# Prologue with adaLN sums in PSUM, idle TensorE products and a reordered GpSimd queue; tail with the first token tile shared

**Profile.** The page is one execution under the profiler, slowest core; times in us unless marked ns, Lnnn a source line. Parts: engine busy times, 40 slices in busy tenths (PEclk is TensorE's granted clock), DMA queues, the critical chain, the costliest instruction groups (busy, mean ns, idle before and its releaser), DMA issues.

```text
span 2150.2 us, 27095 instructions
## 1 busy us (share of the span) xinstructions
PE 2098.3 (98%) x9499; PEld 1708.8 (79%) x9499; DVE 1174.3 (55%) x1898; ACT 1035.5 (48%) x1872; POOL 1406.9 (65%) x1769
## 2 busy tenths in 40 slices
PE   6999999999999999999999999999999999999996
PEld 5787778787888788888788888888778888888885
DVE  5698878675414454877532545587641444233224
ACT  3575356554515675364633656234552464333332
POOL 5987767765678787875557885564546776545453
PEclk9999999999999999999999999999999999999998
DMA  7644544533433354553233332332323232434332
GB/s 265 172 128 151 153 130 143 154 108 92 127 116 117 100 157 135 146 160 96 74 93 108 108 108 86 101 103 70 97 73 105 86 101 82 125 99 127 91 94 70
DMA packets 422164, 250.05 MB, mean 116 GB/s; under 512 B 49061, under 2 KB 393997, under 8 KB 422029
## 3 DMA queue, kind: packets, MB, share of 16 engines
q1 hardware_dynamic: 421162, 248.03, 38.8%
q10 hardware_dynamic: 867, 0.29, 0.1%
HBM read 242.71 MB, written 4.26 MB: 115 GB/s over the span
## 4 chain that ended last, share of the span: by engine, by line
PE 86%; POOL 5%; DVE 3%; ACT 3%; issue 1%; DMA 1%; SPq 0%; DVEq 0%; ACTq 0%; POOLq 0%
PE fg L802 27%; PE fg L804 27%; PE fg L803 27%; POOL w_lo L1717 3%; PE bank_s L880 1%; POOL ada_acc L1788 1%; DVE first_acc L1318 1%; ACT ada L1172 1%; PE bank_t L902 1%; DMA stage_in<-in_x_dram 1%; PE bank_t L889 1%; PE bank_l L819 1%; PE bank_l L912 0%; PE bank_l L814 0%; PE bank_l L824 0%
## 5 line engine op out<-in xcount | busy, mean ns | idle before, releaser
L1717 POOL TENSOR_TENSOR w_lo<-raw,w_hi 128x256 fp32r<-128x256 f32 (+1 forms) x1440 | 1041.7, 755 | 676.8 <-ACT w_hi L1022 675.9
L802 PE MATMUL fg<-u_hi,w_hi 128*128 128x512 f32 x2112 | 844.7, 400 | 10.5 <-POOL w_lo L1717 4.4
L804 PE MATMUL fg<-u_hi,w_lo 128*128 128x512 f32 x2112 | 826.3, 391 | 0.0
L803 PE MATMUL fg<-u_lo,w_hi 128*128 128x512 f32 x2112 | 826.0, 391 | 0.0
L1022 ACT ACTIVATE w_hi<-raw 128x1024 fp32r<-128x1024 f32 (+2 forms) x392 | 379.4, 968 | 423.8 <-PE fg L804 351.4
L802 PEld LDWEIGHTS fg<-u_hi,w_hi 128*128 128x128 f32 x2112 | 398.8, 189 | 109.6 <-issue 20.6
L803 PEld LDWEIGHTS fg<-u_lo,w_hi 128*128 128x128 f32 x2112 | 399.2, 189 | 85.5 <-issue 5.4
L804 PEld LDWEIGHTS fg<-u_hi,w_lo 128*128 128x128 f32 x2112 | 398.8, 189 | 85.2
L1639 DVE SCALAR_TENSOR_TENSOR x<-fg,mod,x 128x512 f32<-128x512 f32 x160 | 119.9, 749 | 353.1 <-PE fg L804 353.0
L1388 DVE SCALAR_TENSOR_TENSOR bank_c<-glu,par,bank_c 128x512 f32<-128x512 f32 x448 | 305.9, 748 | 0.1
L802 PE MATMUL fg<-h_hi,w_hi 128*128 128x512 f32 x704 | 279.5, 397 | 0.0
(11 more groups left out here) (240 smaller groups left out, 1776.4 us busy)
## 6 DMA issues: line engine op xcount, KB each, us to landing
raw<-in_w_up_dram SPq DMA_DIRECT2D x176, 512.0 KB, 3.8
ada<-in_w_ada_ffn_dram SPq DMA_DIRECT2D x48, 512.0 KB, 4.6
raw<-in_w_down_dram SPq DMA_DIRECT2D x64, 384.0 KB, 3.4
raw<-in_w_in_dram SPq DMA_DIRECT2D x40, 512.0 KB, 3.9
raw<-in_w_down_dram SPq DMA_DIRECT2D x64, 320.0 KB, 3.1
ada<-in_w_ada_mix_dram SPq DMA_DIRECT2D x32, 512.0 KB, 4.5
raw<-in_w_in_dram SPq DMA_DIRECT2D x32, 256.0 KB, 3.8
raw<-in_w_out_dram SPq DMA_DIRECT2D x32, 256.0 KB, 2.8
```

The lines of the kernel that those rows point to most:

```text
L802: pe.matmul(out[:], hi[:, k, :], rhi, start=k == order[0], stop=False)
L803: pe.matmul(out[:], hi[:, k, :], rlo, start=False, stop=False)
L804: ins = pe.matmul(out[:], lo[:, k, :], rhi, start=False, stop=k == order[-1])
L1717: ins = pool.tensor_tensor(w_lo[n % NRAW][:, ks, :], raw[n % NRAW][:, ks, :], w_hi[n % NHI][:, ks, :].bitcast(F32), ALU.subtract)
```

**Starting point.**

| what | value |
| --- | --- |
| median of 3 runs | 2151.9 us (2150.28 to 2152.97) |
| the profiled execution's own time | 2151.96 us |
| its span in the trace | 2150.2 us, granted clock 0.992 |
| TensorE busy | 2098.3 us, 98% |
| GpSimd busy | 1406.9 us, 65% |
| VectorE busy | 1174.3 us, 55% |
| ScalarE busy | 1035.5 us, 48% |
| DMA | 250.05 MB, mean 116 GB/s |

**Task.**

```python
def adaln(c, w, b):
    mod = (c @ w + b)[:, None, :]
    shift, scale, gate = jnp.split(mod, 3, axis=-1)
    return shift, scale, gate
...
    cos, sin = rotary_tables(positions)
    for l in range(DEPTH):
        shift, scale, gate = adaln(c, w_ada_mix[l], b_ada_mix[l])
        u = x * (1.0 + scale) + shift
        y = hybrid_mixer(u, w_in[l], conv_w[l], conv_b[l], conv_ln_g[l], conv_ln_b[l],
                         sinks[l], w_out[l], cos, sin)
        x = layer_norm(DN_ALPHA * x + (1.0 + gate) * y, ln1_g[l], ln1_b[l])
        shift, scale, gate = adaln(c, w_ada_ffn[l], b_ada_ffn[l])
        u = x * (1.0 + scale) + shift
        y = conv_gated_mlp(u, w_up[l], ffn_conv_w[l], ffn_conv_b[l], w_down[l])
        x = layer_norm(DN_ALPHA * x + (1.0 + gate) * y, ln2_g[l], ln2_b[l])
    return x
```

**Change tried.** In the prologue, the running adaLN sums of VectorE stand in a PSUM bank and go to SBUF only with the last step; of the fourth column chunk TensorE takes two of the eight row tiles and not one. Products of the identity with itself (`idle_products`) are placed between TensorE's early steps; nothing reads them. The loads of the sinks are issued by ScalarE ahead of its other work, and not by SyncE behind the third and fourth slab. GpSimd makes one rotary table, the low part of the third slab, clears `glu`, makes the low part of the fourth slab, and only then makes the other table and clears the rest; the sine step moves one slab back, and the loads of the tables with it. ScalarE splits the third slab before its last two inputs. In the tail GpSimd works on the first token tile in place of the fourth, ScalarE makes its copy ahead of the squares, and the stores go out in the order 1, 2, 0, 3.

```diff
-FIRST_ADDS = [(p, k) for p, (_, _, k0, k1, _, _) in enumerate(FIRST_PIECES) for k in range(k0, k1) if k < DT - 1]
+FIRST_ON_PE = [range(DT - 2, DT) if c0 == 3 * T else range(DT - 1, DT) for c0, _, _, _, _, _ in FIRST_PIECES]
+FIRST_ADDS = [(p, k) for p, (_, _, k0, k1, _, _) in enumerate(FIRST_PIECES) for k in range(k0, k1) if k not in FIRST_ON_PE[p]]
...
-    put(0, "sin")
-    put(1, "tab")
+    put(1, "sin")
+    put(2, "tab")
     for part in range(4):
-        put(2 + part // 2, "cst", 0, part)
+        put(3 + part // 2, "cst", 0, part)
...
+        first_bank = {0: bank_l, 2: fg[2], 1: bank_c[0], 3: bank_c[1]}
...
-            def load_sinks():
-                for l in range(DEPTH):
-                    for s in (0, 1):
-                        src = a["sinks"][l].rearrange("(o j s) -> s o j", o=1, s=2)[s]
-                        with nc.allow_non_contiguous_dma(reason="eight numbers"):
-                            sp.dma_start(nsink[s * CHUNK:(s + 1) * CHUNK, l, :], src.to_broadcast([CHUNK, QT])).then_inc(in_sinks, 16)
...
-            for t in range(TB, TT):
-                sp.wait_ge(*((y_last, 2 * (t - TB + 1)) if t < TT - 1 else (y_end, 2)))
+            for t in (TB + 1, TB + 2, TB, TB + 3):
+                sp.wait_ge(*((y_last, 2 * (t - TB)) if t > TB else (y_end, 2)))
...
+            def idle_products(n, bank):
+                for _ in range(n):
+                    pe.matmul(bank[:, 0:P], ident, ident, start=True, stop=True)
+
             def first_sums(half):
                 bank = (bank_s, bank_t)[half]
                 take("st"[half], fold_step, FOLDED["half", half])
                 for p, (c0, c1, k0, k1, _, _) in enumerate(FIRST_PIECES):
                     if k1 == DT and (p >= TB) == half:
                         o = TB if c0 >= D else 0
+                        if o:
+                            idle_products(*((6, fg[0]) if half == 0 else (4, bank_s)))
                         pe.wait_ge(in_first[p], 16)
-                        for i in range(TB):
-                            pe.matmul(bank[:, o + i:o + i + 1], first_rows(p, DT - 1)[:, i * P:(i + 1) * P], ccol[:, DT - 1:DT],
-                                      start=(o, i) == (0, 0), stop=False)
+                        for k in FIRST_ON_PE[p]:
+                            for i in range(TB):
+                                pe.matmul(bank[:, o + i:o + i + 1], first_rows(p, k)[:, i * P:(i + 1) * P], ccol[:, k:k + 1],
+                                          start=(o, i) == (0, 0), stop=False)
+                        if o:
+                            idle_products(*((3, fg[0]) if half == 0 else (1, bank_s)))
                         pe.wait_ge(first_add, sum(n <= p for n, _ in FIRST_ADDS))
...
             def first_rest():
+                pe.wait_ge(fold_step, FOLDED["half", 0])
                 first_sums(1)
...
+                idle_products(8, bank_s)
...
+            pe.wait_ge(set_col, 1)
             for t in range(TB):
+                if t >= 2:
+                    idle_products(6, fg[0])
                 x_to_features(t, bank_c if t % 2 else (bank_t, bank_s))
...
-            pe.wait_ge(set_col, 1)
             first_sums(0)
+            idle_products(12, fg[0])
...
+            for l in range(DEPTH):
+                for s in (0, 1):
+                    src = a["sinks"][l].rearrange("(o j s) -> s o j", o=1, s=2)[s]
+                    with nc.allow_non_contiguous_dma(reason="eight numbers"):
+                        act.dma_start(nsink[s * CHUNK:(s + 1) * CHUNK, l, :], src.to_broadcast([CHUNK, QT])).then_inc(in_sinks, 16)
...
+                if k == DT - 2:
+                    split_hi(2)
                 first_inputs(k)
...
-            split_hi(2)
...
+                if t == 0:
+                    act.wait_ge(y_out[t], 16)
+                    for half in (0, 1):
+                        act.activation(stage_out[t][:, half * T:(half + 1) * T], last_banks[2 * t + half][:], ACT.Identity,
+                                       bias=tok[:, 2, t:t + 1]).then_inc(last_mean, 1)
...
-            t = TB - 1
-            act.wait_ge(y_out[t], 16)
-            for half in (0, 1):
-                act.activation(stage_out[t][:, half * T:(half + 1) * T], last_banks[2 * t + half][:], ACT.Identity,
-                               bias=tok[:, 2, t:t + 1]).then_inc(last_mean, 1)
+            t = 0
...
+                acc = first_bank[c0 // T]
                 if k == 0:
-                    dve.tensor_scalar(first_acc[:, c0:c1], first_rows(p, k), ccol[:, 0:1], None, ALU.mult).then_inc(first_add, 1)
+                    if p == TB:
+                        for half in (0, 1):
+                            dve.wait_ge(x_evac[half], TB)
+                    dve.tensor_scalar(acc[:], first_rows(p, k), ccol[:, 0:1], None, ALU.mult).then_inc(first_add, 1)
                 else:
                     dve.wait_ge(first_add, n)
-                    dve.scalar_tensor_tensor(out=first_acc[:, c0:c1], in0=first_rows(p, k), scalar=ccol[:, k:k + 1],
-                                             in1=first_acc[:, c0:c1], op0=ALU.mult, op1=ALU.add).then_inc(first_add, 1)
+                    dve.scalar_tensor_tensor(out=first_acc[:, c0:c1] if k + 1 in FIRST_ON_PE[p] else acc[:], in0=first_rows(p, k),
+                                             scalar=ccol[:, k:k + 1], in1=acc[:], op0=ALU.mult, op1=ALU.add).then_inc(first_add, 1)
...
-            for t in range(TB - 1):
+            for t in range(1, TB):
...
-            angles()
-            pool.wait_ge(ada_sum, 1)
+            angles(0)
+            split_lo(2)
+            pool.wait_ge(set_pe, 4)
+            for j in range(CT):
+                history(0, j)
+            split_lo(NHI)
+            angles(1)
             pool.memset(kz[:], 0.0).then_inc(kv_hist, 1)
             pool.memset(v_t[:, 0:CHUNK], 0.0).then_inc(kv_hist, 1)
             for buf in swapped:
                 pool.memset(buf[:], 0.0).then_inc(swap_clear, 1)
-            pool.wait_ge(set_pe, 4)
-            for j in range(CT):
-                history(0, j)
-            split_lo(2)
             for n in range(NSLAB):
                 for step in STEPS[n]:
                     if step[0] == "ro":
                         rope(*step[1:])
                 late = POS["o", 0, 0, 7] <= n <= POS["o", 0, 0, 7] + 1
-                if n + NHI < NSLAB and not late:
+                if 0 < n < NSLAB - NHI and not late:
```

More of the change, by code:

```diff
@@ L712, in _ @@
                 load_w(n)
-            load_sinks()
             for t in range(TB, TT):
@@ L1704, in _ @@
                     cols = slice(half * T, (half + 1) * T)
-                    dve.wait_ge(tok_z, 2 * t + half + 1)
+                    dve.wait_ge(tok_z, 2 * (t - 1) + half + 1)
                     dve.scalar_tensor_tensor(out=stage_out[t][:, cols], in0=last_banks[2 * t + half][:], scalar=y[:, t:t + 1],
@@ L1727, in step_, with angles @@
                 pool.wait_ge(angle_step, steps[0])
[L1729 to L1735, removed]
+            def angles(i):
+                if i == 0:
+                    pool.wait_ge(in_const, 16 * IN_CONST)
+                    pool.wait_ge(in_pos, 16 * HALF)
+                    step_(pool.tensor_copy(ang[:], pos[:]))
+                    step_(pool.tensor_scalar(ang[:], ang[:], inv_freq, None, ALU.mult))
+                for quarter, shift in (((0.25, np.pi / 2), (0.0, 0.0))[i],):
                     step_(pool.tensor_scalar(turns[:], ang[:], float(np.float32(0.5 / np.pi)), quarter, ALU.mult, ALU.add))
@@ L1743, in angles @@
                     step_(pool.tensor_scalar(tabs[i][:], tabs[i][:], -PI_DOWN, None, ALU.max))
-                assert steps[0] == ANGLE_STEPS
+                assert steps[0] == (2 + ANGLE_STEPS) // 2 + (ANGLE_STEPS - 2) // 2 * i
             def history(mi, j):
```

**Predicted.** TensorE was taken as full over most of the span, the change acting on the first 60 us and last 25. Start 4.5 plus tail 1.0 gave 5.5 us off 2151.9: 2146.5 us, range 2142.5 to 2151.0.

**Outcome.** New time over old: 1.0033, so close to no change.

The changed kernel takes 2158.35 us (median of 10 runs, 2154.71 to 2162.36) against 2151.06 us before: ratio 1.0033, 95% interval 1.0023 to 1.0042, so 5 to 9 us slower. The profiled execution is the slowest of the ten, 2162.36 us (span 2160.6), 10.4 us above that of the kernel before (2151.96), so distances between the two traces overstate the 7.3 us of the medians.

What follows compares the result with a forecast made beforehand.

Steps and rivals of the forecast that it cites:

- The other table and the clears only move behind: GpSimd's prologue order: the fifth slab's low part was to start near 60.5 us, not 62.82.
- The prediction's way to the other side: Prologue loads: sinks' transfers hold up tokens and adaLN rows 3 us, GpSimd starts the fifth slab later: 2154 us; slower 0.09.
- ScalarE's later start: Prologue, within the slower case: ScalarE was to start 4.4 us later with the sinks among the first loads.
- Sums in PSUM: VectorE's adaLN sums, second half of the columns: fourteen steps before the fold in about 10 us, not 14, starting 2 us earlier.
- The second half of the first slabs: TensorE, first two slabs: second half starts near 41 us, not 47.59, and saves up to 3 us more.
- The wait for the third slab: TensorE's 3.11 us wait at 59.21 was to go, as split tables let GpSimd deliver the low part in time.
- The tail: End of the kernel: copy delays DVE about 0.9 us, small steps without GpSimd's multiply return about 1.7; net 1 us.
- The lead: TensorE's lead in the prologue: some 9 us, which the prediction said it can't keep.
- the 4.5 us of the prediction: Gain at the kernel's start, limited to what GpSimd gains: about 4.5 us.
- 2.3 and 2.0: The start's two terms: 2.3 us gained by GpSimd, plus 2.0 us of its idle time.

**Why the prediction was wrong.**

It forecast 5.5 us faster; measured is 7.3 us slower. The main cause is GpSimd's new order, with the sine and table steps that moved with it: with the former order put back alone, and everything else of the change kept, the kernel takes 2148.5 us, 9.9 less than the changed kernel and 2 less than the one before. How much the order costs is set by the late loads: with the sinks loaded as before it costs 3.2 us (2151.4 against 2148.3), with the sinks' tiny transfers ahead of the prologue's loads 9.9 us. Putting the sinks' load back alone recovers 6.9 us and only reaches the kernel before; with the former order the medians show no cost of their place (2148.5 and 2148.3).

**The step that failed: "The other table and the clears only move behind, so GpSimd starts the fifth slab's low part near 60.5".** It put GpSimd's waits for the high parts of the third and fourth slab at nothing. Those high parts depend on the last adaLN piece, the fold and, for the fourth slab, the end of the first one. GpSimd waited 5.96 and 3.87 us for them in the changed kernel, idle, while the second table and the clears stood behind them in its queue. So 7.7 us of work that had filled a wait now stood between the fourth slab and the fifth. Measured is 70.49 us. The fifth slab's own high part was a second bound that the step left out: it was ready at 64.39 us in the changed kernel, and in none of the seven other profiled kernels did its low part start before 62.1. From there on GpSimd has little idle time to give back, as the prediction had read from its busy time of 23.0 in 25 us; its rotary work gates the first scores, which started at 121.80 and not 115.57, and TensorE waited 4.29 us there.

Putting the same new order alone into the kernel before shows it without late loads: GpSimd waited 2.59 and 3.41 us, started the fifth slab's low part at 66.42 and not 62.82, and the time rose from 2150.9 to 2154.1 us. GpSimd's order and the sine and table steps weren't run apart. In the changed kernel the chain of waits from 59.9 to 90.3 us is GpSimd's own work; only then does it wait, 1.90 us, for a transfer of the rotary work.

**What the wait cost behind the scores.** The prediction had no term for it. Behind the wait of 4.29 us the granted clock fell to 0.76 and 0.82 in the two windows from 120 to 128 us, where the kernel before has 1.00, and the eight score products took 1.88 us against 1.16. That took the changed kernel from 6.2 to 7.8 us behind. The kernel with the sinks read in fewer packets waited 4.31 us at the same place, and its clock is 0.57 in the window 120 to 124 us. In these traces 6.2 at the scores, 1.6 behind them and 1.0 off in the tail come to 6.8 us, near the 7.3 of the medians.

**The loads.** The prediction's way to the other side had the mechanism, tiny sink transfers that hold up the tokens and adaLN rows, but took it for unlikely (slower 0.09), sized the delay at 3 us and the time at 2154 us. Measured is 6.2 us: the last adaLN piece had landed at 41.3 and not 35.1 us. With the sinks' load moved alone, the kernel before rose from 2150.7 to 2155.5 us. With the sinks read in 320 packets and not 1,088, the changed kernel fell to 2153.4 us and the piece landed at 36.3. ScalarE's later start, forecast as 4.4 us, was 2.8 (12.78 against 9.99); the run with fewer packets keeps it, so it isn't what delays the loads. The Trainium skill, DMA: Bandwidth & Descriptors, section "Issuing engines are not separate DMA queues", says that loads started by ScalarE, SyncE or GpSimd run on the same 16 DMA engines and "interleave with each other"; the trace agrees: while ScalarE's sinks were in flight, the rate between 15 and 25 us was 253 and 173 GB/s, against 388 and 351 before.

**Sums in PSUM: right in size, wrong in place.** The steps were to need about 10 us and not 14, and start 2 us earlier. They took 10.3 us (33.39 to 43.65; before 29.39 to 43.47, 14.1), but began 4 us later, as the first fold came at 31.93 and VectorE then waited 1.10 us for the next adaLN piece. With the sinks alone back at SyncE they began at 26.96, 2.4 us earlier, as forecast. VectorE's timeline of the changed kernel:

```profile
34.18 3.99 DVE L1339 SCALAR_TENSOR_TENSOR bank_c<-first_ada,ccol,bank_c 128x512 f32<-128x512 f32 x5
```

That is 0.80 us for each, against 1.38 for each of six in the kernel before (8.29 us). But that price held only beside GpSimd's low parts of the first inputs. The next six, with the accumulator still in SBUF, took 0.80 us each in the kernel before as well, beside GpSimd's rotary table:

```profile
38.64 4.82 DVE L1318 SCALAR_TENSOR_TENSOR first_acc<-first_ada,ccol,first_acc 128x512 f32<-128x512 f32 x6
```

GpSimd gained too: its four low parts of the first inputs took 5.52 us and not 6.60, and its first rotary table 6.4 us (39.46 to 45.90) and not 9.5 (37.61 to 47.13). The Trainium skill, SBUF — State Buffer, section "Who interferes with whom", states that a VectorE instruction with two SBUF inputs contends with a GpSimd instruction that reads SBUF, and that one with at most one SBUF input, outside the 2-port modes, doesn't. The rows agree, with the loss on VectorE in the first stretch and on GpSimd in the second.

**The second half of the first slabs** was to start near 41 us. It started at 52.65. With the sinks alone back at SyncE it was 44.84. Of the 3.8 us that were still missing there, the rows place 3.4. VectorE's steps, waits for adaLN pieces included, took 11.0 us (26.96 to 37.97) and not 10, which leaves them 0.6 late. The fold came only at 41.44: VectorE waited 3.48 us for TensorE's sums, against 2.04 in the kernel before, as idle products and the second row tile stood in TensorE's queue, 1.4 us more. And idle products ran from 41.56 to 45.19 us while the first low part was ready at 43.44, another 1.4. The prediction put the idle products' own time at nothing here. It also read the clock of this stretch in the kernel before as "about half" at the lower level. A mean of 0.62 between the levels 0.50 and 1.00 is three quarters, 6 of 8 us, which fits its saving of up to 3 us.

**The wait for the third slab** (3.11 us) did go, as forecast. It was worth nothing to the first scores: TensorE waited 2.52 us before 73.52 and 4.29 before the scores instead.

**The tail: right.** Forecast was a net 1 us. From the start of the last transposes to the end of the span it is 21.94 us against 22.96. The first small steps run without GpSimd beside them:

```profile
2149.47 0.15 DVE L1719 TENSOR_TENSOR small<-tok 128x4 f32<-128x4 f32 x1
2149.66 0.17 DVE L1720 TENSOR_SCALAR small<-small 128x4 f32<-128x4 f32 x1
```

In the kernel before the same two took 0.88 and 1.20 us. They start 0.7 us later after the first transposes than before (10.81 against 10.09), where 0.9 was forecast, and the two steps give back 1.8, where 1.7 was. The four other profiled kernels with the new tail show 21.8 to 21.9 us, the two built on the kernel before 22.9 to 23.0.

**What the rest is worth.** With order and sinks both as before, the sums in PSUM, the idle products, the earlier third split and the tail together give 2148.3 us, 2.6 less than the kernel before (ratio 0.9988, interval 0.9979 to 0.9998). About 1.0 of it is the tail. The other 1.6 can't be placed in the prologue from the profile: the first scores start at 116.36 us there, 0.8 later than before, and the fifth slab's weights land only at 63.3. The lead shows behind them, and there this execution has a granted clock of 1.00 from 190 to 240 and from 720 to 780 us, where the kernel before has 0.97 in both. With the sinks at ScalarE and GpSimd's former order the first scores start at 112.29, 3.3 us earlier than before. That is the nearest any of these kernels comes to the 4.5 us of the prediction, whose own terms, 2.3 and 2.0, add up to 4.3.

Open: the profiled execution of the changed kernel is 11.4 us behind at the last transposes. Of this 7.8 are there by 226 us; another 3.1 came between 226 and 365 us and 0.5 behind that, where nothing was changed. This execution is the slowest of ten, and no run separates chance from cause. The sums, the idle products and the earlier split were not run one by one.

**What to carry to other kernels.**

Before work is put in front of other work on an in-order engine, ask when its inputs are ready in the new kernel: work without inputs from others (tables, clears) belongs in the waits, not behind them. Two moves in one prologue can cost more together than apart: on top of the rest of this change the new order alone cost 3.2 us, the sinks' new place alone 0.2, both together 10.1. Four loads of a kilobyte aren't small if they are 1,088 packets: here they held up the loads in flight beside them, so they belong where nothing urgent is in flight.

**What the runs showed of the hardware.**

- Four loads of 1 KB each in single 4-byte numbers (1,088 packets) cost the loads beside them about 40% of their rate for 10 us (from a mean of 370 GB/s over two windows of 5 us to 213), though the DMA share in those windows fell from 1.04 and 1.09 to 0.80 and 0.60: the engines show as less busy, not more. With 320 packets the rate was 355 and 359 GB/s. Issued by SyncE (38.09 to 42.54 us in the kernel before), the same loads are followed by a window, 45 to 50 us, with 0 GB/s, while SyncE is still issuing token loads (42.59 to 48.83).
- The idle products didn't hold TensorE's clock. In the changed kernel it was busy all of 30 to 35 us, idle products for much of it, and the granted clock of that window is 0.50, the lower level (1.2 GHz); in the kernel before it was busy 2.28 of those 5 us at 1.00. Ahead of the fall it had waited 1.69 and 0.54 us around the one-column sums of 27.6 to 31.8 us. With the sinks back at SyncE those two waits are gone (one of 0.82 us before 30.05 is left), and the clock stayed at 1.00 until 40 us, then fell to 0.66 in the window 40 to 45 us with TensorE again busy throughout.
- Idle products can stand in front of real ones: in the changed kernel VectorE had the first low part of the second half ready at 50.86 us, and TensorE, with 3.73 us of idle products from 49.27, began at 52.65.
- A wait of TensorE was followed by a stretch at the lower level: 2.52 us before 73.52, and the products `fg<-u_hi,w_hi` from 74.43 took 0.63 to 0.78 us each and not the 0.39 of before the wait; 4.29 us before 121.80, and the granted clock is 0.76 in the window 120 to 124 us.
